# A two-layer PEER trunk: the gate multiply goes to GpSimd, and the gate window takes two gathered rows per unit

**Profile.** One profiled execution on the slowest core, in us unless ns is written; L12 is line 12 of the kernel. 1 busy time (PEld: TensorE's weight loads), 2 busy tenths in 40 slices (PEclk: granted clock), 3 DMA queues, 4 the chain that ended last, 5 costly groups with the idle time before them and its releaser, 6 DMA issues.

```text
span 3783.7 us, 33254 instructions
## 1 busy us (share of the span) xinstructions
PE 3014.4 (80%) x11580; PEld 2048.6 (54%) x11580; DVE 2191.2 (58%) x4190; ACT 557.8 (15%) x1339; POOL 1244.9 (33%) x1028
## 2 busy tenths in 40 slices
PE   7998863897577989999369978999555998889960
PEld 6447531786543656664155557688455465556520
DVE  0216489964665656426852226388775865655678
ACT  1001110003630000000022321110166000000000
POOL 0000123361244556415600000013631145465665
PEclk9999975998678999999679979999766999999985
DMA  8125379795469999969911114367942799899997
GB/s 324 57 89 200 122 289 344 280 402 178 132 227 397 377 364 390 374 216 410 411 60 67 36 65 178 100 212 287 406 151 95 244 398 385 333 391 366 410 407 308
DMA packets 260812, 991.36 MB, mean 262 GB/s; under 512 B 24628, under 2 KB 57652, under 8 KB 227124
## 3 DMA queue, kind: packets, MB, share of 16 engines
q0 software_dynamic: 147456, 536.94, 37.4%
q1 hardware_dynamic: 109856, 438.33, 30.9%
q10 hardware_dynamic: 3352, 14.18, 1.0%
HBM read 970.32 MB, written 19.04 MB: 261 GB/s over the span
## 4 chain that ended last, share of the span: by engine, by line
PE 55%; DMA 21%; DVE 10%; ACT 4%; POOL 4%; issue 4%; SPq 1%; DVEq 0%; ACTq 0%; POOLq 0%
PE psum L672 16%; PE psum L684 14%; DMA big<-in_v,idx 6%; PE psum L711 6%; PE psum L520 5%; DMA wring<-in_wstream 5%; POOL big L1644 4%; PE psum L486 4%; DMA wring<-in_d 4%; DMA big<-in_u,idx 3%; PE psum L594 2%; DMA rows<-in_d 2%; ACT rows L927 2%; PE psum L567 1%; PE psum L633 1%
## 5 line engine op out<-in xcount | busy, mean ns | idle before, releaser
L1644 POOL DMA_INDIRECT big<-in_u,idx x512 | 652.7, 1275 | 1710.0 <-DVE dots L1371 805.2
L1644 POOL DMA_INDIRECT big<-in_v,idx x512 | 592.0, 1156 | 796.6 <-DVE hs L1381 592.8
L1381 DVE SCALAR_TENSOR_TENSOR hs<-big,dots,hs 128x1024 f32<-128x1024 f32 x512 | 645.6, 1286 | 132.9 <-DMA big<-in_v,idx 131.9
L1371 DVE CUSTOM_DVE_ANT_0 big<-big,hs 128x1024 f32<-128x1024 f32 x512 | 609.2, 1223 | 106.7 <-DMA big<-in_u,idx 101.4
L672 PE MATMUL psum<-hT,wring 128*128 128x256 f32 x2720 | 613.3, 386 | 59.0 <-DMA wring<-in_d 59.0
L684 PE MATMUL psum<-wring,big 128*128 128x512 f32 x1376 | 607.2, 597 | 30.0 <-DMA wring<-in_v 28.4
L672 PEld LDWEIGHTS psum<-hT,wring 128*128 128x128 f32 x2720 | 527.1, 194 | 154.4 <-issue 81.9
L684 PEld LDWEIGHTS psum<-wring,big 128*128 128x128 f32 x1376 | 263.4, 192 | 344.8 <-issue 311.6
L711 PE MATMUL psum<-rows 128*128 128x128 f32 x1024 | 209.2, 388 | 173.1 <-ACT rows L927 173.1
L672 PE MATMUL psum<-hT,rows 128*128 128x256 f32 x1376 | 312.9, 387 | 34.8 <-DMA rows<-in_d 34.8
L672 PEld LDWEIGHTS psum<-hT,rows 128*128 128x128 f32 x1376 | 267.2, 195 | 83.3 <-issue 46.5
(11 more groups left out here) (181 smaller groups left out, 2495.9 us busy)
## 6 DMA issues: line engine op xcount, KB each, us to landing
wring<-in_wstream SPq DMA_DIRECT2D x116, 1024.0 KB, 4.9
wring<-in_v SPq DMA_DIRECT2D x86, 1024.0 KB, 9.2
wring<-in_d SPq DMA_DIRECT2D x85, 1024.0 KB, 8.0
rows<-in_d SPq DMA_DIRECT2D x43, 1024.0 KB, 7.8
rows<-in_v SPq DMA_DIRECT2D x42, 1024.0 KB, 9.3
spread<-wring SPq DMA_DIRECT2D x32, 512.0 KB, 2.6
big<-spread SPq DMA_DIRECT2D x16, 1024.0 KB, 21.5
big<-in_wfirst SPq DMA_DIRECT2D x8, 1024.0 KB, 22.3
```

The source lines that it names most:

```text
L1371: dve.tensor_tensor_reduce(buf, buf, hs[:, t, :], 1.0, 0.0, ALU.mult, ALU.add, dots[:, t, s:s + 1]).then_inc(g_used, 1)
L1381: dve.scalar_tensor_tensor(total, ring[:, q % RING, :], dots[:, t, s:s + 1], total, ALU.mult, ALU.add).then_inc(g_used, 1)
L1644: pool.indirect_dma_start(ring[:, q % RING, :], None, table, bass.IndirectOffsetOnAxis(ap=idx[:, t, s:s + 1], axis=0)).then_inc(g_got[q % ...
```

**Starting point.**

| What | Value |
|---|---|
| Time, median of 3 (lowest to highest) | 3786.4 us (3768.65 to 3789.66) |
| The profiled execution's own time, its span | 3785.5 us, 3783.7 us |
| Busy: TensorE, VectorE, ScalarE, GpSimd | 3014.4 us (80%), 2191.2 us (58%), 557.8 us (15%), 1244.9 us (33%) |
| Gathered rows | 1024, 536.94 MB |
| DMA over the span | 262 GB/s |
| DMA and GB/s in the gate windows | 0.42 and 135 (905 to 1100 us), 0.40 and 134 (2732 to 2928 us) |
| DMA and GB/s from 1674 to 1900 us | 1.01 and 400 |
| Last gathered row added, layer 1 | 3757.2 us (start of the addition) |

**Reference program.**

```python
def peer(h, w_q, sub_keys, u, v):
    ...
    s_top, i_top = lax.top_k(sub_scores, PEER_TOPK)            # 2 x 16 keys of 128, per head
    ...
    best_s, best_pos = lax.top_k(cand_s, PEER_TOPK)            # 16 of 256 pairs, 8 heads
    expert_idx = jnp.take_along_axis(cand_i, best_pos, axis=-1)  # = key1 * 128 + key2
    gates = jax.nn.softmax(best_s, axis=-1).astype(h.dtype)
    ...
    def block(args):
        xb, ib, gb = args                                      # 128 tokens
        ub = jnp.take(u, ib, axis=0)
        vb = jnp.take(v, ib, axis=0)
        act = jax.nn.gelu(jnp.einsum('td,ted->te', xb, ub))
        return jnp.einsum('te,ted->td', gb * act, vb)
```

**Patch.** GpSimd multiplies the one-hot of the first key by the gates; the multiply stands in its program before the gather that runs six rows ahead of the unit's first. VectorE takes two rows per unit in both layers, one before and one after it weighs. ScalarE does the Relu before it copies the unit before. In layer 1 the gelu of the first tile stands at unit 13 of the window instead of behind it. `GELU1_AT` goes from pair 30 to pair 24 in layer 0 and stays after the last pair in layer 1, and `WEIGH_AT` (first row counted from the window's last, and step) is set anew.

```diff
--- before.py
+++ after.py
@@ -94,8 +94,10 @@
 PIECES = 12
 G0_AT = (128, 104)
 ROUTE_FIRST = (True, False)
-WEIGH_AT = ((52, 7), (16, 7))
-GELU1_AT = (30, W_PAIRS)
+WEIGH_AT = ((45, 8), (24, 8))
+GELU1_AT = (24, W_PAIRS)
+BESIDE = 2
+GELU0_UNIT = (None, 13)
 SOFT1_AT = 10
 GATES1_END = 180
 HOT_ROW = (7, 8)
@@ -313,7 +315,7 @@
         d_got = [sem(f"d_got{n}") for n in range(DSLOTS)]
         d_used = [sem(f"d_used{n}") for n in range(DSLOTS)]
         at_ok, ohg_ok, oh2_ok, g_mm, c_ok = sem("at_ok"), sem("ohg_ok"), sem("oh2_ok"), sem("g_mm"), sem("c_ok")
-        staged, weighed = sem("staged"), sem("weighed")
+        staged, weighed, hot_ok = sem("staged"), sem("weighed"), sem("hot_ok")
         g_put = [sem(f"g_put{b}") for b in range(2)]
         g_got_back = [sem(f"g_got_back{b}") for b in range(G_BUFS)]
         y_ok, stored = sem("y_ok"), sem("stored")
@@ -914,6 +916,8 @@
             def second_hot(L):
 
                 for u in range(UNITS_G):
+                    if u == GELU0_UNIT[L]:
+                        gelus(L, 0)
                     n = UNITS_G * L + u
                     if n >= 2:
                         act.wait_ge(g_mm, n - 1)
@@ -921,10 +925,10 @@
                     for j in range(U_TOK):
                         me(act.activation(hot[:, j, :], iota_keys, ACT.Abs, scale=-1.0,
                                           bias=sel_T[:, 1, u * U_TOK + j:u * U_TOK + j + 1]))
+                    me.sync()
+                    act.activation(hot, hot, ACT.Relu, scale=-1.0, bias=one).then_inc(oh2_ok, 1)
                     if u > 0:
                         stage_gates(L, u - 1)
-                    me.sync()
-                    act.activation(hot, hot, ACT.Relu, scale=-1.0, bias=one).then_inc(oh2_ok, 1)
                 stage_gates(L, UNITS_G - 1)
 
             def stage_gates(L, u):
@@ -956,8 +960,6 @@
                 if G0_AT[L] == SLOTS:
                     gelus(L, 0)
                 second_hot(L)
-                if G0_AT[L] < SLOTS:
-                    gelus(L, 0)
                 if L == 1:
                     load(rows[:, F_GATE0, :], gains[0:1, 5 * D:6 * D].to_broadcast([P, D]), "gainf")
                 for m in range(W_PAIRS):
@@ -1412,9 +1414,9 @@
                     dve.tensor_tensor(xs[:, t, :], xs[:, t, :], big[:, 8 + d, :], ALU.add).then_inc(x_ffn[L], 1)
                 dve.wait_ge(x_ffn[L], NT)
 
-            def sel_cols(row, u):
-
-                return sel_T[:, row, u * U_TOK:(u + 1) * U_TOK].unsqueeze(2).to_broadcast([P, U_TOK, NK])
+            def sel_cols(u):
+
+                return sel_T[:, 0, u * U_TOK:(u + 1) * U_TOK].unsqueeze(2).to_broadcast([P, U_TOK, NK])
 
             def first_hot(L, u):
 
@@ -1422,12 +1424,7 @@
                 if n >= 2:
                     dve.wait_ge(g_mm, n - 1)
                 all_keys = iota_keys.unsqueeze(1).to_broadcast([P, U_TOK, NK])
-                me(dve.tensor_tensor(ohg[u % 2], all_keys, sel_cols(0, u), ALU.is_equal))
-
-            def first_hot_gates(u):
-
-                me.sync()
-                dve.tensor_tensor(ohg[u % 2], ohg[u % 2], sel_cols(2, u), ALU.mult).then_inc(ohg_ok, 1)
+                dve.tensor_tensor(ohg[u % 2], all_keys, sel_cols(u), ALU.is_equal).then_inc(hot_ok, 1)
 
             def weigh_acts(L, u):
 
@@ -1441,11 +1438,9 @@
                     if u < UNITS_G:
                         first_hot(L, u)
                     if u > 0:
-                        beside(u - 1)
-                    if u < UNITS_G:
-                        first_hot_gates(u)
-                    if u > 0:
+                        beside(BESIDE * (u - 1))
                         weigh_acts(L, u - 1)
+                        beside(BESIDE * (u - 1) + 1)
 
             def weigh_chunk(L, m):
 
@@ -1492,8 +1487,8 @@
                         for part in range(parts):
                             gate_weights_end(L, part)
                 dve.wait_ge(sel_ok, DENSE * (L + 1))
-                to = G0_AT[L] + UNITS_G if ROUTE_FIRST[L] else SLOTS
-                window_gates(L, lambda u: take(L, G0_AT[L] + u) if G0_AT[L] + u < to else None)
+                to = G0_AT[L] + BESIDE * UNITS_G
+                window_gates(L, lambda u: take(L, G0_AT[L] + u))
                 start, every = WEIGH_AT[L]
                 for n in range(to, 2 * PER_TILE):
                     take(L, n)
@@ -1636,8 +1631,17 @@
 
         @block.gpsimd
         def _(pool):
+            def weigh_hots(L, u):
+
+                pool.wait_ge(hot_ok, UNITS_G * L + u + 1)
+                gate = sel_T[:, 2, u * U_TOK:(u + 1) * U_TOK].unsqueeze(2).to_broadcast([P, U_TOK, NK])
+                pool.tensor_tensor(ohg[u % 2], ohg[u % 2], gate, ALU.mult).then_inc(ohg_ok, 1)
+
             def gather(L, table, t, phase, s):
 
+                i = SLOTS * phase + s - G0_AT[L] - RING + BESIDE
+                if i >= 0 and i % BESIDE == 0 and i // BESIDE < UNITS_G:
+                    weigh_hots(L, i // BESIDE)
                 q = 2 * PER_TILE * L + SLOTS * phase + s
                 if q >= RING:
                     pool.wait_ge(g_used, q - RING + 1)
```

**Forecast.** A ring of ScalarE, TensorE and VectorE bounds the gate windows, then TensorE's weight chunks and the gathered rows; savings 22 + 53 + 6 = 81 us, taken as 75 us, gave 3,711 us, range 3,660 to 3,765 us.

**Outcome.** The edit saved 1.1% of the run time.

| | before | after |
|---|---|---|
| Time, median | 3783.08 us (3768.65 to 3789.66, 4 runs) | 3738.39 us (3734.75 to 3744.89, 4 runs) |
| Span of the profiled execution | 3783.7 us | 3733.4 us |
| Ratio after/before, 95% interval | | 0.9889, 0.9855 to 0.9923 |
| Busy: TensorE, VectorE, GpSimd | 3014.4, 2191.2, 1244.9 us | 3023.0, 2218.8, 1437.1 us |

The kernel before has a fourth run here, so its median is 3,783.1 us and not the 3,786.4 us of its first three. The change took 45 us off, 1.1%. The time lies in the stated range (3,660 to 3,765 us), 27 us above the 3,711 us forecast.

A forecast was written before the change was run, and what follows sets the result against it.

The forecast's parts named there:

- this term: Layer 0: the second tile's gelu moves to pair 24, 83 us earlier, less about 30 us of shared DMA; 53 us saved.
- The failed step: Gate windows of both layers: the unit falls from about 6.1 to 5.75 us, 11 us off each window.
- the forecast unit of 5.75 us: Gate windows: expected time per unit, with GpSimd's multiply and two gathers, 5.6 us, as its new bound.
- the ring: Gate windows: ScalarE, TensorE and VectorE hand 32 units round at about 6.1 us a unit.
- The way to a slower kernel: Gate windows: GpSimd's multiply and VectorE's two-input operations block each other; unit 7.6 us, time about 3,823 us; slower, chance 0.08.
- the 6 us forecast: Layer 1 after its window: rows reach the gelu some 55 us early and wait; end at 3,751 against 3,757 us.

**Why the prediction was right in direction, and 27 us too low.**

**The main cause of the gain is the place of one gelu.** In layer 0 the gelu of the second gathered tile stood in ScalarE's order after pair 30 of the dense stream, and VectorE waited 78.6 us for it. With only that constant changed to pair 24 the kernel took 3,729.9 us against 3,778.5 us, which is 49 us less; with only it and the weighing's row numbers put back in the changed kernel, it took 3,780.9 us, no faster than before. The forecast had this term as 83 us earlier less 30 us for six more pairs that share the DMA with the last 128 rows, 53 us. In the changed kernel the gelu ran 82.8 us earlier (1,590.9 us against 1,673.7 us), the last 128 rows took 23 us longer (251 us against 228 us), and the last row of layer 0 came 60 us earlier. VectorE still waited 80.9 us for the gelu, since it reached it that much earlier too.

**That layer 0 came out near its forecast was in part luck.** The forecast had 53 us for the gelu and 11 us for the window, 64 us. Counted from the first gate product to the joining of the last tile's two sums, layer 0 took 992.2 us before and 930.0 us in the changed kernel, 62 us less. But the gelu moved alone took it to 947.7 us, and the change without the gelu's move to 971.5 us: the gelu is worth 42 to 45 us, and the rest 18 to 21 us although the window grew. This rest came behind the window. TensorE went from the last gate product to the end of pair 24 in 485 us instead of 493 us; and VectorE, which behind the gelu still waited 36.2 us for ScalarE's activations of the dense chunks when the gelu alone was moved, did not wait for them in the changed kernel, whose weighing stands at other rows. How much each of the two gave was not tested. Layer 1 took 9 to 17 us of it back, in the same pairs of kernels; and the timed medians show no net gain of the rest.

**The failed step is the window: 11 us off each was forecast, and each grew, by 5.8 and 9.8 us.** Together that is 22 us promised and 16 us lost, 38 us of the sum. Two terms were mis-sized. The first is the unit before: the forecast took 6.1 us, a stretch of 195 us over 32 units with the ends of the window in it. From weighing to weighing the older unit took 5.92 us in layer 0 and 5.79 us in layer 1, so that even the forecast unit of 5.75 us would have saved only 5 and 1 us. The second is the unit after, 6.09 and 6.10 us on average. The forecast summed it for GpSimd from a multiply of 2.3 us and two gathers of 1.64 us, 5.6 us, and took 5.75 us. The multiply was shorter, 1.91 us, but the gathers beside it took 1.79 and 1.99 us, and 0.46 us of issue lay between them: 6.15 us in the unit read. The multiply's own term was put too high, the gathers' too low, and the issue between them was not in the sum. The older gathers stood between idle stretches of GpSimd, and no row of them shows what one takes behind a multiply; with the multiply back on VectorE the median gather of the window took 1.68 us again. Why it takes longer beside the multiply stays open.

**What was not seen is what the window could have given.** The forecast noted that the early Relu takes ScalarE's copy out of the ring, but put no price on it. Alone it took the kernel to 3,673.0 us against 3,786.9 us, 114 us less: the windows fell from 186.2 and 182.6 us to 133.1 and 132.8 us. In the ring before, VectorE's weighing (0.69 us), ScalarE's copy (0.60 us) and Relu (1.14 us) and TensorE's matmuls (3.76 us in one unit) followed one another in every unit; with the Relu ahead, the matmuls of a unit no longer wait, through that copy, for the weighing of the unit before. The changed kernel has the same early Relu and windows of 192 us. With its multiply put back on VectorE, and still two rows per unit, it took 3,682.1 us, 56 us less, and windows of 166 us. So the move to GpSimd alone cost 56 us (52 us by the ratios). In layer 0's window that kernel and the one with the early Relu alone differ by the second row only, so the second row is what lies between 133 and 166 us; VectorE was then busy 164.2 of 167 us.

**The way to a slower kernel was half there.** It was that GpSimd's multiply and VectorE's two-input operations hold each other up. One does: VectorE's row beside the multiply took 2.60 us instead of 1.28 us and ended 1.09 us after the multiply did, while the weighing beside it, with one input in SBUF and one in PSUM, kept 0.69 us. By the Trainium skill, "SBUF — State Buffer", section "SBUF: two separate sides", an operation of VectorE with two SBUF inputs and one of GpSimd that reads SBUF share a port pair under an exclusive lock, and whichever comes second waits for the whole of the other; the trace agrees on who shares the port, 2.60 and 0.69 us. On who waits it agrees only in part: where the row's recorded start lay up to 0.31 us ahead of the multiply's, the row still was the one that waited, took up to 3.31 us and ended 1.09 us after the multiply; there the measurement decides. Only in two units, where the row started 0.91 us ahead, did it run in 1.27 us, and the multiply took 2.12 us instead of 1.91 us. The multiply took 1.90 to 1.92 us in 60 of 64 units. So the hold-up fell on VectorE, which had slack, and not on GpSimd, which set the pace: the unit went to 6.15 us and not to the 7.6 us of that case. By the Trainium skill, "GPSIMD Engine Reference", section "3.1 Elementwise — side-by-side cycle accounting", an addition of two tensors runs 1.96 times slower on GpSimd, an estimated 2.4 us for VectorE's 1.22 us. This multiply took 1.91 us, 1.57 times, and the measurement decides.

**Layer 1 gained nothing beside its window, where 6 us were forecast, and two errors cancelled.** The forecast was that 40 rows more in the window would reach the gelu early and wait there. The wait was 119.2 us, not 55 us. From the window's end to the last pair TensorE took 28 us longer (17 us to the first pair, 11 us over the pairs), which was not foreseen, and after the gelu the rows took 207 us and not the 228 us assumed from layer 0: 28 us lost and 21 us won, which together leave nothing of the 6 us forecast. That the wait held the end is shown: with layer 1's gelu moved to pair 24 as well, the kernel took 3,681.1 us, 57 us less, and that wait shrank to 21.2 us.

The sum, forecast and measured in the two traces: windows 22 us won against 16 us lost, the rest of layer 0 53 us against 66 us (the 60 us at its last row and the 6 us that its window had lost), the rest of layer 1 6 us against none; 81 us (taken as 75 us) against 50 us of span. The timed medians differ by 45 us. Three things stay open. Between the window of layer 1 and its first pair a chunk of the second table took 31.5 us to land instead of 13.9 us; it took 31.5 to 32.4 us in all kernels with two rows per unit and 13.6 to 14.0 us in those with one, so it goes with the extra rows, but which transfer it queued behind was not tested. The early Relu together with the moved gelus, at one row per unit and with the multiply on VectorE, was not tried; with the early Relu alone VectorE still waited 78.6 us for layer 0's gelu. And the first gelu of layer 1, put inside the window, was not tested alone; before, VectorE waited under 3 us for it.

**What to carry to other kernels.**

A change of many parts is priced part by part: here one constant was worth the whole net gain, a reordering worth 114 us alone was hidden in it, and the two parts that the change was named for, the multiply on GpSimd and the second row per unit, ate that. When an engine waits for another's in-order instruction, first ask what stands ahead of it in that engine's program, before moving work between engines; two instructions of ScalarE swapped (Relu and copy) and one gelu moved were worth more than all the rows taken in the window. Work is moved to an idle engine only after its whole unit is added up with durations taken beside the work it will meet, ports included; and work taken ahead pays only if the next wait in order moves with it.

**What the runs showed of the hardware that was not expected.**

- A multiply of 128x1024 float32 on GpSimd took 1.91 us, 1.57 times VectorE's 1.22 us. The indirect gathers beside it took 1.79 and 1.99 us, where the median gather took 1.68 us both in the older window (its mean is 1.64 us) and with the multiply back on VectorE. In layer 0's window of that last kernel six of 62 gathers took 4.0 to 5.0 us, which puts its mean at 1.91 us; no run tells why.
- VectorE's row operation beside it, with two inputs in SBUF, took 2.60 us instead of 1.28 us in many units and up to 3.31 us. It ended 1.08 to 1.09 us after the multiply wherever it met one, also where it had started up to 0.31 us ahead of it; only with a start 0.91 us ahead, in two units, was it done in 1.27 us. In the window of layer 0 that is 129.3 us for 64 rows instead of about 82 us.
- TensorE's granted clock is a mean over stretches at its two levels, 1.2 and 2.4 GHz (0.5 and 1.0 of full speed). In the two gate windows, where TensorE pauses in every unit, it was 0.66 and 0.68 before, 0.61 and 0.58 in the changed kernel, 0.75 and 0.73 with the multiply on VectorE, and 0.81 and 0.81 with the early Relu alone; in the dense chunks right behind the older window (1,100 to 1,200 us) it was 1.00. The median matmul of the windows took 421 ns before and 275 ns with the early Relu alone. So in these four kernels the shorter window also had the quicker matmuls; what each of the two gave was not measured apart.
- Back-to-back VectorE operations of 1.22 to 1.28 us started 1.13 to 1.20 us apart, so a sum of durations overstates a full VectorE by about 8% (5.7 us summed, 5.26 us measured per unit).
